# Weight tiles with 68 moving columns as one 128-column product, and a transfer queue that does not wait for the cache pages

## The chip, the cores and the metric

The kernel runs on all 8 cores of one Trainium2 chip. The metric is device time in microseconds (us) of the slowest core; before the change it is 364.05 us, the median of 3 runs (361.42 to 365.15).

## The reference

One layer of a decoder is computed for two groups of tokens with the same weights: a prompt of 512 tokens, and 8 samples of 4 new tokens each with 1024 tokens of past. All is float32.

```
h  = rmsnorm(x, norm1_g);  z = h @ w_in       # q,k,v,f of the forgetting attention, q,k,v of the window attention, two gates
A  = forgetting attention: 8 heads x 64, QK norm, logits plus a cumulated sum of log sigmoid(f + b_f), causal
B  = dilated sliding window: 8 heads x 64, QK norm and rotary, patterns (128,1), (512,4), (2048,16)
m  = sigmoid(g_fox) * (A @ w_o_fox) + sigmoid(g_dsw) * (B @ w_o_dsw)
x  = x + m @ w_out
x  = x + (silu(u @ w_gate) * (u @ w_up)) @ w_down,   u = rmsnorm(x, norm2_g), hidden 2816
```

The samples read their past keys, values and log-forget values through a page table (8 pages of 128 positions for each sample), and the window attention reads a window buffer of 1024 positions. Returned are the outputs of both groups, the new keys, values and log-forget values, and the shifted window buffers.

## The kernel before

Each core owns 64 of the 512 prompt tokens and one sample with its 4 new tokens. These 68 columns (`OW`) are the moving side of everything that is computed for a core's own tokens. Keys and values of all 512 + 4 tokens are computed on every core, in a split precision (a rounded part and a rest, three passes; lines 858 and 919).

The work on TensorE is one stream in program order. `JOBS` (a list of jobs in the order in which TensorE does them) is: the first branch's keys, its queries (the first q job), transposes of the norm factors, the forget column, values, the first gate job, then the second branch's keys, queries, second gate job, values, and the third and fourth gate jobs. The prompt's first three score products (lines 809 and 811) stand ahead of the third gate job. The attention of the own prompt tokens follows, then the sample's attention. The fourth gate job is laid in quarters between the sample's steps: tile 0 ahead of the transposed probabilities, tile 1 behind the sample's value products, tiles 2 and 3 after the last transposes. Then come the two output projections (`attended`, 64 tiles for both branches), `w_out` (`merged`, 64 tiles), gate and up (`normed`, 22 units of 16 tiles; behind the first unit stand 8 products of line 1068 for the mean of squares, with a 128x128 constant as weights and 68 moving columns), and down (`hidden`, 8 outputs of 22 tiles).

Every product with 68 moving columns except line 1068 goes through one helper, `narrow` (lines 786 to 791): the weight tile is 128x128, and the helper makes two matmuls of it, 64 weight columns each, into PSUM partitions 0 to 63 and 64 to 127. Line 790 is the `mm` in it. The tiles are 64 in the two q jobs, 128 in the four gate jobs, 64 for `attended`, 64 for `merged`, 352 for gate and up and 176 for down.

Weights come in units of 128 rows by 2048 floats (1 MB; 0.7 MB for down) over SyncE's queue into ring places; `unit(n)` waits until the products of the unit that held the place before are done. The places are 8 until the feed-forward part, and 16 in it, 8 of them on memory that the earlier parts used. What is behind a wait in this queue waits too.

The eight cache pages are gathered by GpSimd (line 414) once the second branch's values are done, since the pages lie where the rounded inputs were: `wait_block_used(pool, VDW)`. GpSimd then adds prefix sums page by page (line 421), each after its page has landed, and copies the log-forget values (line 423, `pre_ok`); TensorE waits for `pre_ok` ahead of line 969. The sample's window keys and values, `dk` (1.28 MB) and five `dv` (0.26 MB each), go to the place of the rounded weights and behind it; SyncE's queue (lines 363 to 371) waits for all eight pages first:

```
            for n in range(NPG):
                sp.wait_ge(cache_in[n], 16)
            sp.dma_start(dkT, dk).then_inc(dsw_in, 16)
```

Behind dk and dv stand the units 22 and 23 (the last two of the output projections), 24 and 25 (first two of `w_out`), the first four of gate and up, and so on.

Of the kernel before, what the change touches and what calls it, by code (L numbers as in the profile page):

```python
# [27 lines left out]
NPG = PAST // PAGE  # L28
# [11 lines left out]
KF, QF, VF, GA0, KDW, QDW, GA1, VDW, GB0, GB1 = range(10)  # L40
# [30 lines left out]
def program(nc, x, x_own, win, wo, wx, ff, dn, par, cst1, cst2, csel, cpage, pages, table, dk, dv, sk, sv,  # L71
# [4 lines left out]
    with ctx:  # L76
# [150 lines left out]
        cache_in = [sem(f"page_in{n}") for n in range(NPG)]  # L227
# [75 lines left out]
        def wait_block_used(eng, blk):  # L303
            eng.wait_ge(main_ps, job_no[LAST_JOB[blk]] + 1)
# [17 lines left out]
        def _(sp):  # L322
# [38 lines left out]
            sp.dma_start(win_v, sv[DS:PAST]).then_inc(win_stored, 16)  # L361
            for n in range(RING, U_WO + 2):
                unit(n)
            for n in range(NPG):
                sp.wait_ge(cache_in[n], 16)
            sp.dma_start(dkT, dk).then_inc(dsw_in, 16)
            for c in range(NDW):
                sp.dma_start(dvr[c], dv[c]).then_inc(dsw_in, 16)
# [415 lines left out]
        def _(pe):  # L784
            mm = nc.tensor.matmul

            def narrow(out, w_, x_, start, stop):

                for g in range(0, 128, 64):
                    i = mm(out[g:g + 64], w_[:, g:g + 64], x_, start=start, stop=stop)  # L790
                return i
            pe.wait_ge(c1_in, 16)

            def keep_clock(n, b=7):
# [84 lines left out]
            for j, job in enumerate(JOBS[0:-1]):  # L879
# [21 lines left out]
                elif kind == "q":  # L901
# [5 lines left out]
                    for m in range(4):  # L907
                        for k in range(KT):
                            i = narrow(bank[b][:, m * OW:m * OW + OW], w_whole(n0 + k // 4, k % 4)[:, m * 128:m * 128 + 128], xo[:, k],
                                   start=(k == 0), stop=(k == KT - 1))  # L910
                    i.then_inc(main_ps, 1)
                elif kind == "v":
# [4 lines left out]
                    for n, (a, e) in enumerate(PASSES):  # L917
                        for k in range(KT):
                            i = mm(bank[b][0:m], xpart[e][:, k, t * 128:t * 128 + m], w_part(blk[br], k)[a],  # L919
                                   start=(n == 0 and k == 0), stop=(n == 2 and k == KT - 1))  # L920
# [5 lines left out]
                elif kind == "f":  # L926
                    pe.wait_ge(wfl_ok, 1)
                    for n, (a, e) in enumerate(PASSES):
                        for k in range(KT):
                            for hf in range(2):  # L930
                                i = mm(bank[b + hf][0:H, 0:HN], wfs[:, a, k], xpart[e][:, k, hf * HN:hf * HN + HN],  # L931
                                       start=(n == 0 and k == 0), stop=(n == 2 and k == KT - 1))
# [6 lines left out]
                else:  # L939
# [3 lines left out]
                    for c in range(4):  # L943
                        out = bank[b][0:H, 128 * c:128 * c + 128]
                        i = mm(out, lf[:, c], ntri, start=True, stop=(c == 0))
                        if c:
                            i = mm(out, lf[:, 0] if c == 1 else lq[:, c - 2], ones_neg, start=False, stop=True)
# [5 lines left out]
            for n in range(2 * NP + 3):  # L953
# [3 lines left out]
                if 2 <= n < 2 * NP + 2:  # L957
# [4 lines left out]
                    for c in range(4):  # L962
                        i = nc.tensor.transpose(bank[3 + m % 2][:, c * 128:c * 128 + 128], P[m % 3][:, c * 128:c * 128 + 128], ident)  # L963
# [9 lines left out]
                if n >= 3:  # L973
# [5 lines left out]
                    for c in range(4):  # L979
                        for j in range(2):  # L980
                            i = mm(bank[5 + m % 2][64 * j:64 * j + 64, 0:OWN], vr[:, br, c, c0 + 64 * j:c0 + 64 * j + 64], PT[m % 2][:, c, 64 * j:64 * j + 64],  # L981
                                   start=(c == 0), stop=(c == 3))
# [25 lines left out]
            for br in range(2):  # L1008
                n, S = (NPG, NDW)[br], (SF, SD)[br]
# [180 lines left out]
```

## Time and profile before

| | |
|---|---|
| median of 3 runs | 364.05 us (361.42 to 365.15) |
| span of the profiled execution, core 3, first to last instruction | 355.9 us |
| time of the profiled execution itself | not recorded apart from its span; the median of the runs is 8.15 us above the span |
| spans of the 8 cores | 351.8 to 355.9 us |
| TensorE matmul busy | 295.3 us (83%), 4553 records |
| ScalarE, VectorE, GpSimd busy | 113.7, 94.1, 23.7 us |
| HBM read and written | 79.26 MB, 5.02 MB |

A record is one entry of the trace for one instruction on an engine. PE is TensorE's matmul and PEld its weight load; DVE is VectorE, ACT ScalarE, POOL GpSimd, SP (SPq) SyncE and its queue. "L790" is line 790 of the kernel. The clock is TensorE's granted clock as a share of 2.4 GHz; 0.5 is 1.2 GHz. In the chain of waits, which is followed back from the last instruction, "issue" is time in which an engine waited for nothing that the profile shows. "x127" is a count of records.

### The profile page before, as it was taken

Reading aid. Unit: us, or ns where it says so; the run is one execution under the profiler, and the core shown is the slowest. Engines: PE = TensorE matmul, PEld = TensorE weight load, DVE = VectorE, ACT = ScalarE, POOL = GpSimd, SP = SyncE. Lnnn points to the kernel's source line nnn. Section 1 sums busy time; section 2 is a strip of 40 time slices with the busy share of each in tenths; the row PEclk is TensorE's granted clock in tenths of the full one; section 3 lists DMA queues with packets and bytes.
Section 4 is the critical chain, followed back from the end, with each engine's and each line's share of the span. In section 5 each row is a group of like instructions: output and inputs, shape, how many; then the busy total and the mean of one; then the engine's idle time right before and its main releaser. Section 6 shows DMA issues by size and latency. Waiting matters only on the chain.

```text
span 355.9 us, 9843 instructions; the slowest of 8 cores (351.8 to 355.9 us)
## 1 busy us (share of the span) xinstructions
PE 295.3 (83%) x4553; PEld 247.9 (70%) x4553; DVE 94.1 (26%) x207; ACT 113.7 (32%) x185; POOL 23.7 (7%) x45
## 2 busy tenths in 40 slices
PE   0689955999989998999979999777778658585897
PEld 0389954788589997787337647677778658585797
DVE  0893233310051457300131722011012111221200
ACT  3666675440321669411022614600140000000000
POOL 2135000010000000100351000000000000000000
PEclk9999996999999999899968999969898896989999
DMA  7999999791094019900399599999999999997600
GB/s 166 314 326 336 369 155 163 152 339 52 13 300 163 2 61 325 315 12 0 26 220 290 183 284 339 332 343 341 339 344 341 328 313 325 326 342 254 201 21 18
DMA packets 14793, 80.73 MB, mean 227 GB/s; under 512 B 2964, under 2 KB 3284, under 8 KB 8160
## 3 DMA queue, kind: packets, MB, share of 16 engines
q1 hardware_dynamic: 11568, 74.73, 67.1%
q0 software_dynamic: 1184, 4.23, 4.3%
q10 hardware_dynamic: 2000, 1.15, 2.1%
q8 instruction: 35, 0.57, 0.7%
q14 instruction: 6, 0.05, 0.1%
HBM read 79.26 MB, written 5.02 MB: 237 GB/s over the span
## 4 chain that ended last, share of the span: by engine, by line
PE 72%; issue 13%; DVE 8%; ACT 4%; DMA 3%; SPq 0%; ACTq 0%
PE psum L790 30%; PE psum L919 16%; PE psum L858 11%; PE psum L838 3%; DMA x_whole<-x 3%; DVE w_rest L600 3%; PE psum L809 3%; DVE x_rest L610 2%; PE psum L931 2%; PE psum L811 1%; ACT w_rounded L439 1%; PE psum L963 1%; PE psum L981 1%; DVE x_squared L607 1%; PE psum L1000 1%
## 5 line engine op out<-in xcount | busy, mean ns | idle before, releaser
L790 PE MATMUL psum<-normed,unit_place 128*64 128x68 f32 x1408 | 53.1, 244 | 21.0 <-issue 20.9
L790 PEld LDWEIGHTS psum<-normed,unit_place 128*64 128x64 f32 x1408 | 51.3, 157 | 22.7 <-issue 22.3
L790 PE MATMUL psum<-x_own_normed,unit_place 128*64 128x68 f32 x768 | 28.1, 236 | 10.6 <-issue 10.2
L790 PEld LDWEIGHTS psum<-x_own_normed,unit_place 128*64 128x64 f32 x768 | 26.2, 148 | 6.3 <-issue 5.4
L600 DVE TENSOR_TENSOR w_rest<-unit_place,w_rounded 128x2048 fp32r<-128x2048 f32 x8 | 18.3, 2287 | 31.0 <-ACT w_rounded L439 30.9
L584 ACT ACTIVATE ffn_sigmoid<-ffn_gate_and_up 128x68 f32<-128x68 f32 x22 | 5.6, 259 | 62.9 <-DVE ffn_gate_and_up L771 62.9
L790 PE MATMUL psum<-hidden,unit_place 128*64 128x68 f32 x704 | 21.3, 223 | 1.7 <-issue 1.7
L790 PEld LDWEIGHTS psum<-hidden,unit_place 128*64 128x64 f32 x704 | 21.1, 137 | 1.9 <-issue 1.9
L771 DVE TENSOR_TENSOR ffn_gate_and_up<-psum,rstd 128x136 f32<-128x136 f32 x22 | 6.5, 299 | 59.4 <-PE psum L790 53.8
L919 PE MATMUL psum<-w_rounded,x_rounded 128*128 128x512 f32 (+1 forms) x80 | 21.9, 418 | 0.0
L919 PE MATMUL psum<-w_rest,x_rounded 128*128 128x512 f32 (+1 forms) x80 | 20.2, 395 | 0.0
L919 PE MATMUL psum<-w_rounded,x_rest 128*128 128x512 f32 (+1 forms) x80 | 20.2, 394 | 0.0
L858 PE MATMUL psum<-x_rounded,w_rounded 128*128 128x258 f32 x128 | 17.9, 292 | 1.2 <-ACT w_rounded L439 0.7
L858 PE MATMUL psum<-x_rounded,w_rest 128*128 128x258 f32 x128 | 17.3, 285 | 1.6 <-DVE w_rest L600 1.6
L858 PEld LDWEIGHTS psum<-x_rounded,w_rounded 128*128 128x128 f32 x128 | 16.3, 190 | 3.1 <-ACT w_rounded L439 2.0
L919 PEld LDWEIGHTS psum<-w_rounded,x_rounded 128*128 128x128 f32 (+1 forms) x80 | 14.4, 180 | 5.4 <-issue 0.5
L858 PEld LDWEIGHTS psum<-x_rounded,w_rest 128*128 128x128 f32 x128 | 16.1, 189 | 2.0 <-DVE w_rest L600 2.0
L708 DVE CUSTOM_DVE_ANT_0 probs<-psum,consts_masks 128x512 f32<-128x512 f32 x8 | 5.5, 691 | 44.7 <-PE psum L811 42.1
L858 PE MATMUL psum<-x_rest,w_rounded 128*128 128x258 f32 x128 | 17.0, 283 | 0.0
L919 PEld LDWEIGHTS psum<-w_rest,x_rounded 128*128 128x128 f32 (+1 forms) x80 | 13.4, 167 | 5.2
L919 PEld LDWEIGHTS psum<-w_rounded,x_rest 128*128 128x128 f32 (+1 forms) x80 | 13.4, 167 | 5.2 <-issue 0.2
L858 PEld LDWEIGHTS psum<-x_rest,w_rounded 128*128 128x128 f32 x128 | 16.1, 189 | 0.0
(205 smaller groups left out, 368.9 us busy)
## 6 DMA issues: line engine op xcount, KB each, us to landing
unit_place<-ff SPq DMA_DIRECT2D x22, 1024.0 KB, 22.0
unit_place<-win SPq DMA_DIRECT2D x20, 1024.0 KB, 17.3
unit_place<-dn SPq DMA_DIRECT2D x16, 704.0 KB, 10.6
unit_place<-wo SPq DMA_DIRECT2D x4, 1024.0 KB, 12.1
unit_place<-wx SPq DMA_DIRECT2D x4, 1024.0 KB, 15.2
x_whole<-x SPq DMA_DIRECT2D x4, 516.0 KB, 11.5
win_k<-sk SPq DMA_DIRECT2D x1, 2040.0 KB, 38.3
win_v<-sv SPq DMA_DIRECT2D x1, 2040.0 KB, 50.9
```

The lines of the kernel that those rows point to most:

```text
L439: nc.scalar.copy(wh[:, q % 2], ring_raw[place_of(n)]).then_inc(wh_ok, 1)
L584: nc.scalar.activation(sg[:, m % 2], gu[:, m % 2, 0], ACT.Sigmoid).then_inc(sg_ok, 1)
L600: V.tensor_tensor(ring_rest[s], ring_raw[s], wh[:, q % 2].bitcast(f32), ALU.subtract).then_inc(wl_ok, 1)
L610: V.scalar_tensor_tensor(xl[:, k], xs[:, k], g1[:, k:k + 1], xh[:, k].bitcast(f32), ALU.mult, ALU.subtract).then_inc(xl_ok, 1)
L708: step.done(V.tensor_tensor_reduce(P[n % 3], score_bank(n), pmask[n // NP], 1.0, NEG, ALU.add, ALU.max, mx[n % 3]))
L771: V.tensor_tensor(gu[:, m % 2], bank[m % 4][:, 0:2 * OW].rearrange("p (e n) -> p e n", n=OW), rstd2.rearrange("p (a n) -> p a n", a=1).to_ ...
L790: i = mm(out[g:g + 64], w_[:, g:g + 64], x_, start=start, stop=stop)
L809: i = mm(score_bank(n), QB[:, n], kT[:, n, 0:TP], start=True, stop=(n >= NP))
L838: i = mm(bank[b + hf][:, 0:n], w_, src[:, hf * HN:hf * HN + n], start=True, stop=True)
L858: i = mm(bank[bank_of(j) + hf][:, 0:HN], w_part((KF, KDW)[br], k)[a][:, m * 128:m * 128 + 128], xpart[e][:, k, hf * HN:hf * HN + HN], star ...
L919: i = mm(bank[b][0:m], xpart[e][:, k, t * 128:t * 128 + m], w_part(blk[br], k)[a], start=(n == 0 and k == 0), stop=(n == 2 and k == KT - 1))
L931: i = mm(bank[b + hf][0:H, 0:HN], wfs[:, a, k], xpart[e][:, k, hf * HN:hf * HN + HN], start=(n == 0 and k == 0), stop=(n == 2 and k == KT ...
```

## The change

The helper makes one matmul of the whole 128x128 weight tile in place of two of 64 columns. SyncE's queue waits, ahead of dk, for the second branch's value products (the ones that last read the memory that dk is written to) in place of all eight pages.

```diff
             for n in range(RING, U_WO + 2):
                 unit(n)
-            for n in range(NPG):
-                sp.wait_ge(cache_in[n], 16)
+            wait_block_used(sp, VDW)
             sp.dma_start(dkT, dk).then_inc(dsw_in, 16)
             for c in range(NDW):
                 sp.dma_start(dvr[c], dv[c]).then_inc(dsw_in, 16)
...
             def narrow(out, w_, x_, start, stop):

-                for g in range(0, 128, 64):
-                    i = mm(out[g:g + 64], w_[:, g:g + 64], x_, start=start, stop=stop)
-                return i
+                return mm(out, w_, x_, start=start, stop=stop)
```

## Rows read from the trace of the kernel before

**Rows 1.** Cores: span in us and mean granted TensorE clock of the slowest.
```profile
core 3: 355.9 us, clock 0.933
```

**Rows 2.** The page: busy us per engine, and DMA's busy tenths by slice.
```profile
PE 295.3 (83%) x4553; PEld 247.9 (70%) x4553; DVE 94.1 (26%) x207; ACT 113.7 (32%) x185; POOL 23.7 (7%) x45
...
DMA  7999999791094019900399599999999999997600
```

**Rows 3.** Chain of waits, of all engines: start us, length us, what.
```profile
38.06 0.87 PE psum L838 x4
...
49.52 7.62 issue
...
57.41 2.02 PE psum L838 x4
...
272.92 4.00 PE psum L790 x127
276.92 3.12 issue
...
333.93 19.64 PE psum L790 x617
```

**Rows 4.** Waits, whole span: who waited for what; total us, times, longest.
```profile
PE psum L790 <- issue: 39.6, 18, 7.6
```

**Rows 5.** DMA queues of the page: packets, MB, share of 16 engines.
```profile
q8 instruction: 35, 0.57, 0.7%
```

**Rows 6.** Windows: length, busy us and count per engine, clock, DMA share, GB/s.
```profile
181.50:191.00 9.50, 7.21 (x130) 6.80 (x130) 1.41 (x5) 0.92 (x3) 2.89 (x8) 0.68 0.97 280
227.40:254.80 27.40, 20.01 (x520) 19.39 (x516) 3.53 (x8) 3.21 (x4) 0.00 (x0) 0.84 1.00 341
254.80:330.50 75.70, 54.68 (x1427) 52.92 (x1427) 14.46 (x63) 10.20 (x27) 0.00 (x0) 0.88 0.96 320
330.50:353.60 23.10, 21.33 (x712) 21.04 (x708) 2.65 (x13) 0.26 (x1) 0.00 (x0) 1.00 0.24 77
```

**Rows 7.** Line 790, the down products: duration ns min/median/max, first and last start.
```profile
L790 PEld LDWEIGHTS psum<-hidden,unit_place x704: 133/137/137, 330.4 to 353.3; 128*64 128x64 f32 x176
L790 PE MATMUL psum<-hidden,unit_place x704: 219/223/273, 330.5 to 353.3; 128*64 128x68 f32 x176
```

**Rows 8.** The same view for line 1068.
```profile
L1068 PEld LDWEIGHTS psum<-h_squared,consts_first x16: 186/192/192, 257.7 to 259.4; 128*128 128x128 f32 x16
L1068 PE MATMUL psum<-h_squared,consts_first x16: 219/275/327, 257.7 to 259.4; 128*128 128x68 f32 x16
```

**Rows 9.** Windows view of line 1068 alone, TensorE.
```profile
257.80:259.40 1.60, 1.60 (x15) 1.00 0.98 348
```

**Rows 10.** Chain of waits between attention and gate and up.
```profile
241.73 0.45 DVE merge_parts L755
...
242.80 1.96 PE psum L790 x59
...
257.77 1.93 PE psum L1068 x16
```

**Rows 11.** Timeline: start us, length us, engine, line, operation; in brackets the idle before.
```profile
100.09 2.28 DVE L600 TENSOR_TENSOR w_rest<-unit_place,w_rounded 128x2048 fp32r<-128x2048 f32 x1
...
142.99 0.75 PE L838 MATMUL psum<-qk_squared,consts_first 128*128 128x272 f32 x2 [2.03 <-ACT qk_rstd L463]
```

**Rows 12.** Timeline of the stretch of the page gathers.
```profile
196.92 0.33 SPq L366 DMA_DIRECT2D dsw_sample_keys<-dk  x1
197.17 0.31 POOL L423 COPY logf_pages<-fox_pages 128x64 f32<-128x64 f32 x1
...
204.32 0.43 PE L969 MATMUL psum<-consts_masks,logf_pages 128*64 128x128 f32 x2
```

**Rows 13.** Windows: DMA while the pages arrive, all engines.
```profile
174.00:178.00 4.00, 4.00 (x9) 1.33 (x8) 1.19 (x4) 0.47 (x2) 2.95 (x3) 0.95 0.77 59
...
194.00:198.00 4.00, 4.00 (x45) 2.56 (x43) 2.49 (x11) 2.61 (x8) 0.91 (x4) 1.00 0.32 128
```

## The prediction, made before the changed kernel was run

> **What bounds the kernel now.** I read the clocks first: the slowest core, core 3, spans 355.9 us [rows 1]. The median of the runs shown is 364.05 us, so 8.15 us lie outside the span; I leave them alone and add my sum to both. Of the page, the busy lines matter next: TensorE is busy for 83% of the span and no other engine above 32%, and DMA is at nine tenths from 222 us until the down projection [rows 2]. Two candidates, then: TensorE and the transfers. The chain of waits decides between them: it is TensorE line 790 (the narrow products) in bursts of about 127 records, broken by pieces called "issue" [rows 3]. In the list of waits, line 790 waits on "issue" for 39.6 us, 18 times, and on no transfer of weights worth a row [rows 4]. While such a wait lasts, all that TensorE has asked for is there, except its own instructions. The instruction queue moved 0.57 MB in 35 packets [rows 5]; divided by TensorE's 9106 loads and matmuls [rows 2] this is some 63 bytes for each, and one packet for some 260 of them. A narrow record is one load and one matmul, so 128 records are one packet. I read the waits as TensorE outrunning its instruction supply while data fills the queues: bursts of 4.0 us in a cycle of 7.1 us [rows 3]. In the down projection, with DMA at 0.24, the same stream has no such waits: 656 records in 19.63 us [rows 3, 6]. This reading is inferred, not shown.
>
> **One 128-column product instead of two of 64.** A float32 product leaves two records in the trace, so a weight tile now costs four (2 halves x 2), and after the change two. Price now: 19.63 us / 656 = 29.9 ns a record, 119.7 ns a tile [rows 3]. Starts lie 30 ns apart though a load lasts 137 ns and a matmul 223 ns [rows 7]: the two column halves work beside each other.
>
> Price after: line 1068 is just this form (float32, 128x128 weights, 68 moving columns), 8 products in 16 records. Their starts run from 257.7 to 259.4, 15 steps, so 113 ns a record [rows 8], at clock 1.00 [rows 9]. Below, 15 records in 1.60 us give 107 ns [rows 9]; above, its 1.93 us in the chain for 16 records give 121 ns [rows 10]. I take 113: it is the pace inside the stream, without its ends. A tile then costs **226 ns** (214 to 241) against 119.7. Why so much for half the records: line 838, with 258 columns, takes 0.87/4 = 217 ns a record [rows 3], 0.84 ns a column, so 68 columns need only 57 ns; the rest to 113 is the load, 192 ns long at 128 columns against 137 at 64 [rows 7, 8].
>
> The Trainium skill (TensorEngine Tiling (Array Packing), Theoretical Speedup) gives up to 2x for a stationary side of at most 64 columns cut into column tiles. By it, undoing the cut would make 119.7 into 239 ns, and the last three stages 656 x 0.013 = 8.5 us longer than by the row; the row stays nearer to this case, and shows a factor of 1.9.
>
> With the halves go half the instructions, and with a packet lasting 128 x 113 ns = 14.5 us, longer than the 7 us cycle, the "issue" waits in the narrow stages should go. The three last stages [rows 6]:
> - Attended and merged, 128 tiles: 28.9 us, plus the pause of 1.1 us for merging (241.73 to 242.80 [rows 10]): 30.0 against 27.4, **+2.6**.
> - Gate and up, 352 tiles: 79.6, plus line 1068's 1.9 [rows 10] and a pause like the one for merging, 1.0: 82.5 against 75.7, **+6.8**. What becomes late next if stalls go is data: a unit of 1.05 MB at 320 GB/s [rows 6] needs 3.3 us, and TensorE uses it in 16 x 0.226 = 3.6. The transfers stay ahead, behind a ring of 16 places.
> - Down, 176 tiles: 39.8 against 23.1, **+16.7**. Nothing hides this: no transfer and no fetch held this stage, and VectorE only adds the tail.
>
> Sum from 227.4 on: +26.1.
>
> Before it, 192 tiles (two q jobs, four gate jobs). The first q job takes a burst of 4.0 us and then 7.62 of "issue", and line 838 behind it 2.02 where the same four records elsewhere take 0.87 [rows 3]. After: 32 x 0.226 = 7.2, and 0.87: -5.5. This is given back. The first gate job stands beside the rounding of the next weights: VectorE ends its second rest at 102.37 [rows 11], and the products that need it start behind that. With 7.2 us in place of 4.0 TensorE itself is last there, and of the 5.5 some 2.8 us are left. The second q and gate jobs cost 2 x 3.2 = 6.4, less the 2.0 us that TensorE waits behind them for ScalarE [rows 11]. The third gate job fills most of 181.5 to 191.0 with stalls and a clock of 0.68 [rows 6]; after, it takes 7.2 and some 1.5 for the low clock, about 0.6 less than now. So -2.8 + 4.4 - 0.6 = **+1.0**. Of the last gate job, the quarters 0 and 1 lie beside softmax and scaling on the other engines and I cost them at nothing (1.8 us each against 1.0; if that cover is gone, 1.6 together). The last half is exposed: 16 x (0.226 - 0.120) = **+1.7**.
>
> **SyncE's queue not waiting for the pages.** Now dk and the five dv start at 196.92, when the last page has landed, and two wo units and two wx behind them [rows 12]. After, dk, dv and the wo units may start at 174, beside GpSimd's eight page gathers, and the two wx once the third gate job is done, near 192. Gain: TensorE waits for none of these [rows 4], and DMA is busy there from the start (0.77 already from 174 to 178) [rows 13], its only quiet stretch lying at the end, so nothing moves the end: 0. Cost: the pages share the engines with 1.28 + 1.28 + 2.1 = 4.7 MB, at 341 GB/s [rows 6] 13.7 us of work, later 2.1 MB more. The prefix sums follow the pages one by one, their copy is done at 197.5, and line 969 needs it at 204.32 [rows 12]: 6.8 us of slack. Between ends: pages untouched, 0; pages pushed by all of it and by the wx, 13.7 + 6 - 6.8 = 12 us late. Behind line 969 stand the last value products, the sample scores, and everything else on TensorE. I take the middle, **+6**, having no row that tells how the queues share.
>
> Sum: 1.0 + 1.7 + 6 + 26.1 = +34.8. Span 391, time 364.05 + 34.8 = **399 us**.
>
> **Rivals.**
> 1. *The wide load hides.* If loads ran under the matmuls, a tile would cost 2 x 57 = 114 ns, stage three 20.1 us (-3.0), and the two stages before would go at the transfers' pace: 22 units x 3.3 = 72.6 (-3.1) and, attended and merged at 128 x 0.114 + 1.1 = 15.7 or, by their data, nearer 22, some -5. The pages' +6 and the first q job's -5.5, kept, nearly cancel: about **353**, faster. For it: the 18 issue waits of 39.6 us are real, and half the instructions would remove them. Against it: line 1068, the same form, at 113 ns. It decides once a tile costs less than about 175 ns: then 656 x 0.051 = 33 us of the 34.8 are gone. The Trainium skill (TensorEngine Tiling (Array Packing), Restrictions and Gotchas) has column tiling exclude fast weight load, so that undoing it could bring a fast load back; the same notes (TensorE: Matmul & The Clock Gate, Weight-path perf modes) restrict it to inputs other than FP32, and line 1068's 192 ns load agrees. Chance 0.07.
> 2. *Clock.* The wide stream's matmuls fill only 57 of 113 ns. If the clock were granted at 1.2 instead of 2.4 GHz over it a tile would cost some 450 ns and the 656 add 147 us: above 500. Against it: line 1068 ran at 1.00 [rows 9], and so did the attention between 194 and 198, where TensorE's short products wait on one another [rows 13]. Chance 0.04.
> 3. *A smaller loss,* 370 to 384: the tile at its low end, the pages on time, and more of the first q job's 5.5 us kept than I leave. Chance 0.09.
> 4. *The parts cancel,* within 1%: a tile near 185 ns. Chance 0.04.
>
> That the edit does not reach the stream is no rival here: every narrow product goes through the one helper, and line 1068 shows the wide form in use.
>
> The forecast has 0.76. Its own ends: 656 x 12 ns = 8 us below and 656 x 15 = 10 above for the tile, 6 either way for the pages: 385 to 415. Another microsecond or so below for what the first q job keeps: **384**; the top I cut at **411**, since both high ends together are unlikely. Anything above 1% (which is about what a measurement of this kernel can tell from no change) and slower: 0.76 + 0.09 + 0.04 = 0.89, faster 0.07, same 0.04.
>
> **What would show it.** Line 790 as 128*128 with starts 113 ns apart and half the records; 39 to 40 us for the down stage at clock 1.00; about 3.6 us a unit in gate and up without "issue" pieces; dk issued at 174 to 176; line 421's last sum after 203. Wrong if starts in down lie below 90 ns, if "issue" waits persist, or if the pages still land by 198.

## The result and the profile after

The changed kernel takes 398.49 us (median of 4 runs, 396.51 to 401.16) where the kernel before, beside it, takes 363.16 (361.42 to 365.15). The ratio is 1.099 (95% interval 1.091 to 1.107): 10% slower. The profiled execution took 396.51 us with a span of 394.7 us, 1.8 us apart. In some executions of any of these kernels the cores of one die show a lower granted clock than the others and the time is some per cent longer; ratios, and times where nothing else is said, are of the other executions.

The page after, with the lines that answer [rows 2] and [rows 5]:

```profile
span 394.7 us, 6447 instructions; the slowest of 8 cores (391.1 to 394.7 us)
...
PE 360.0 (91%) x2857; PEld 320.2 (81%) x2857; DVE 94.1 (24%) x207; ACT 114.0 (29%) x185; POOL 23.7 (6%) x45
...
PEclk9999999999999999999965799999999999999999
DMA  7999996926600674029997291999999986651000
...
q8 instruction: 22, 0.36, 0.4%
```

TensorE's records have gone from 4553 to 2857, its busy time has risen from 295.3 to 360.0 us, and the instruction packets have fallen from 35 to 22. A clear hole stands in the busy tenths of the engines near the middle (slices 21 and 22 of 40), with the clock at 0.5 to 0.7 in it and just behind it; DMA is busy across most of it.

The narrow products after, against [rows 7] (the helper's line is 788 here, and the lines behind it have numbers lower by three, so that line 969 is 966):

```profile
L788 PEld LDWEIGHTS psum<-hidden,unit_place x352: 192/192/192, 352.9 to 392.1; 128*128 128x128 f32 x176
L788 PE MATMUL psum<-hidden,unit_place x352: 275/275/275, 352.9 to 392.1; 128*128 128x68 f32 x176
```

352 records start between 352.9 and 392.1, 351 steps, so 111.7 ns a record and 223.4 a tile. The windows of the three last stages, against [rows 6]:

```profile
243.20:272.10 28.90, 28.69 (x258) 28.58 (x257) 3.53 (x8) 3.21 (x4) 0.00 (x0) 1.00 0.91 288
272.10:352.80 80.70, 80.58 (x722) 80.44 (x721) 14.49 (x63) 10.32 (x27) 0.00 (x0) 1.00 0.86 292
352.80:392.40 39.60, 39.59 (x355) 39.45 (x354) 2.65 (x12) 0.26 (x1) 0.00 (x0) 1.00 0.08 27
```

Busy time fills the stages: the "issue" waits are gone, the clock is 1.00 throughout, and the length is the tiles' price, with two short pauses. The chain of waits shows where else time went, against [rows 3, 10]:

```profile
46.95 7.09 PE psum L788 x64
54.05 0.92 PE psum L835 x4
...
61.67 27.89 PE psum L916 x120
...
99.31 11.76 PE psum L855 x96
...
144.83 27.87 PE psum L916 x120
...
182.16 34.09 DMA fox_pages<-table,page_rows
...
216.87 0.69 PE psum L966 x2
...
230.40 1.93 PE psum L788 x16
...
237.70 1.93 PE psum L788 x16
...
278.04 114.36 PE psum L788 x1024
```

The first q job (7.09 us) has no wait behind it and values start at 61.67; before, after the 7.62 us wait, they started at 67.19. Behind the values the chain leaves TensorE for GpSimd's gathers, and from 182.16 it is 34.09 us of page transfer. The wait itself, in the list of waits (total us, times, longest):

```profile
PE psum L966 <- POOL logf_pages L422: 17.6, 1, 17.6
```

And GpSimd's work on the pages (the same columns as [rows 7]):

```profile
L420 POOL TENSOR_TENSOR logf_page_prefix<-logf_page_prefix,fox_pages x8: 199/201/361, 187.0 to 216.3; 128x8 f32<-128x8 f32 x8
L422 POOL COPY logf_pages<-fox_pages x1: 233/233/233, 216.6 to 216.6; 128x64 f32<-128x64 f32 x1
```

The last page sum comes at 216.3 (before: just ahead of 197.17), and TensorE, free since 199.26 (216.87 - 17.61), waits 17.6 us. The timeline of SyncE's queue, against [rows 12], shows what the diff says:

```profile
172.72 0.33 SPq L365 DMA_DIRECT2D dsw_sample_keys<-dk  x1
173.09 4.09 SPq L367 DMA_DIRECT2D dsw_sample_values<-dv  x5
177.23 1.31 SPq L345 DMA_DIRECT2D unit_place<-wo  x2
186.13 0.91 SPq L345 DMA_DIRECT2D unit_place<-wx  x2
```

Between the two profiled spans (core 3 before and core 7 after; 355.9 and 394.7, +38.8 us) the time divides so, by the start of the same products:

| stretch | before | after | difference |
|---|---|---|---|
| up to the place of line 969 (TensorE ready for it) | 204.3 | 199.3 | -5.1 |
| waiting there for the page sums | 0 | 17.6 | +17.6 |
| from there to the attended stage | 23.1 | 26.3 | +3.2 |
| attended and merged | 27.4 | 28.9 | +1.5 |
| gate and up | 75.7 | 80.7 | +5.0 |
| down, to the end of the span | 25.4 | 41.9 | +16.5 |

The first row compares two single cores, and it misleads: core 3 was the last of the eight to reach line 969 before, core 7 one of the first after. All eight cores are set side by side under the first experiment. In the third row 1.8 of the 3.2 us are low clock right behind the page wait. The same 61 records, from line 969 to the sample's first score product, in the windows view after and before:

```profile
216.87:221.96 5.09, 5.09 (x61) 4.21 (x61) 1.28 (x2) 1.01 (x3) 0.00 (x0) 0.52 0.01 3
204.32:207.64 3.32, 3.26 (x61) 2.62 (x61) 1.61 (x3) 1.70 (x6) 0.00 (x0) 1.00 1.00 244
```

### The profile page after: what moved, and what is told of

Same layout as the page of the kernel before. It is cut to its first block, busy times and chain, and to the rows that moved or that the text cites. A ratio compares the mean times of both kernels' runs of the same rounds, so it can differ in the third digit from the quotient of the medians.

```text
span 394.7 us, 6447 instructions; the slowest of 8 cores (391.1 to 394.7 us)
## 1 busy us (share of the span) xinstructions
PE 360.0 (91%) x2857; PEld 320.2 (81%) x2857; DVE 94.1 (24%) x207; ACT 114.0 (29%) x185; POOL 23.7 (6%) x45
## 4 chain that ended last, share of the span: by engine, by line
PE 80%; DMA 12%; DVE 4%; POOL 2%; issue 1%; ACT 1%; SPq 0%; POOLq 0%
PE psum L788 46%; PE psum L916 14%; PE psum L855 10%; DMA fox_pages<-table,page_rows 9%; DMA unit_place<-win 3%; PE psum L835 3%; POOL fox_pages L413 2%; PE psum L928 1%; DVE w_rest L599 1%; PE psum L1020 1%; PE psum L997 1%; PE psum L978 1%; DVE x_rest L609 1%; DVE x_squared L606 1%; DVE x_squared L603 1%
## 5 line engine op out<-in xcount | busy, mean ns | idle before, releaser
L788 PE MATMUL psum<-normed,unit_place 128*128 128x68 f32 x704 | 79.2, 275 | 0.1
L788 PEld LDWEIGHTS psum<-normed,unit_place 128*128 128x128 f32 x704 | 78.8, 192 | 0.3 <-DVE normed L762 0.3
L788 PEld LDWEIGHTS psum<-x_own_normed,unit_place 128*128 128x128 f32 x384 | 43.7, 192 | 1.7 <-issue 1.0
L788 PE MATMUL psum<-x_own_normed,unit_place 128*128 128x68 f32 x384 | 44.2, 275 | 0.4 <-ACT sample_new_values L490 0.4
L788 PE MATMUL psum<-hidden,unit_place 128*128 128x68 f32 x352 | 39.5, 275 | 0.0
L788 PEld LDWEIGHTS psum<-hidden,unit_place 128*128 128x128 f32 x352 | 39.4, 192 | 0.0
L916 PE MATMUL psum<-w_rounded,x_rounded 128*128 128x512 f32 (+1 forms) x80 | 20.6, 399 | 0.0
L855 PE MATMUL psum<-x_rounded,w_rounded 128*128 128x258 f32 x128 | 19.5, 310 | 1.0 <-ACT w_rounded L438 1.0
L855 PEld LDWEIGHTS psum<-x_rounded,w_rounded 128*128 128x128 f32 x128 | 17.8, 207 | 3.1 <-ACT w_rounded L438 2.6
L855 PE MATMUL psum<-x_rounded,w_rest 128*128 128x258 f32 x128 | 17.2, 284 | 0.6 <-DVE w_rest L599 0.6
L916 PEld LDWEIGHTS psum<-w_rounded,x_rounded 128*128 128x128 f32 (+1 forms) x80 | 13.4, 167 | 5.0 <-issue 0.5
L966 PE MATMUL psum<-consts_masks,logf_pages 128*64 128x128 f32 x2 | 0.7, 444 | 17.6 <-POOL logf_pages L422 17.6
## 6 DMA issues: line engine op xcount, KB each, us to landing
unit_place<-ff SPq DMA_DIRECT2D x22, 1024.0 KB, 17.2
```

Of the source, the lines that this page charges most:

```text
L788: return mm(out, w_, x_, start=start, stop=stop)
L855: i = mm(bank[bank_of(j) + hf][:, 0:HN], w_part((KF, KDW)[br], k)[a][:, m * 128:m * 128 + 128], xpart[e][:, k, hf * HN:hf * HN + HN], star ...
```

## The experiments

Where nothing else is said an experiment starts from the kernel before; spans are of the slowest core of its profile. The chips differ somewhat, so each time stands beside the kernel before on the same chip. Some were timed in one or two executions only; this is said where it is so.

**The two parts alone.** The wide product alone (SyncE's queue waits for the pages):

```diff
-                for g in range(0, 128, 64):
-                    i = mm(out[g:g + 64], w_[:, g:g + 64], x_, start=start, stop=stop)
-                return i
+                return mm(out, w_, x_, start=start, stop=stop)
```

> The wide product alone; SyncE's queue waits for the pages as before. If the page wait of 17.6 us in the changed kernel comes from the queue's order alone, line 969's wait for the page sums is gone and about 17 us come off: 381 us, pages' last sum near 196. Rival: the pages are late because TensorE now reaches that point 5 us earlier (199 instead of 204); then some 3 to 5 us of wait remain at most and the rest of the 17 us is the queue, so 384. Rival: the queue's order is harmless and the pages were slow for another reason: 397.

Measured: ratio 1.071 (1.049 to 1.092), 386.75 to 391.19 us where the kernel before gave 361.99 to 365.93. The last page sum came at 197.1 and TensorE waited for no page, on any core. So the wait is the queue's doing. But only some 11 of the 17.6 us came off (387.67 us in the median for 398.49), where 17 had been expected, and the cores of this run differ by up to 9 us (spans and mean clocks):

```profile
core 4: 385.9 us, clock 0.969
...
core 7: 376.7 us, clock 0.995
```

The windows view from 177 to 201 us (the third gate job and the first attention heads), of core 4:

```profile
177.00:201.00 24.00, 24.00 (x101) 18.52 (x100) 4.16 (x14) 4.05 (x12) 6.46 (x15) 0.53 0.84 210
```

And of core 7:

```profile
177.00:201.00 24.00, 23.42 (x244) 17.33 (x243) 10.03 (x34) 10.50 (x29) 5.62 (x15) 1.00 0.82 231
```

Same kernel, same 24 us: core 4 gets a clock of 0.53 and finishes 101 records, core 7 gets 1.00 and 244. In the changed kernel four cores had such a spell of low clock too (core 5, 178 to 196, clock 0.50), but there the page wait lay behind it and swallowed it: core 5 waited 4.9 us for the pages, core 7, without the spell, 17.6. All eight cores, in us from the span's start, with the mean in brackets:

| | before | wide product alone | changed kernel |
|---|---|---|---|
| TensorE ready for line 969 | 192.5 to 204.3 (198.8) | 197.0 to 209.8 (205.3) | 198.3 to 209.1 (203.5) |
| its wait there for the page sums | 0 to 3.3 (0.7) | 0 | 4.9 to 17.6 (11.3) |
| start of the attended stage | 221.5 to 228.8 (225.1) | 225.2 to 234.4 (230.5) | 239.6 to 243.2 (241.4) |
| end of the span | 351.8 to 355.9 (354.6) | 376.7 to 385.9 (381.9) | 391.1 to 394.7 (392.8) |

This is why 11 us came off and not 17: without the page wait most cores are held back by the slow third gate job, to 205.3 in the mean. The landing of the pages, at nearly the same time on all cores, sets the pace of the changed kernel. The table also shows what the queue's order was meant to give: before, TensorE waited for dv ahead of line 1000 on cores 4, 5 and 7 (0.6, 3.5 and 4.9 us), and after on none.

The queue's order alone:

```diff
-            for n in range(NPG):
-                sp.wait_ge(cache_in[n], 16)
+            wait_block_used(sp, VDW)
```

> The queue's order alone, with two 64-column products as before. If the transfers ahead of the pages set their landing, the last page sum comes at about 216 again and TensorE waits 216.9 - 204.3 = 12.5 us for it; behind it the narrow stages keep their issue waits, so the time is 363 + 12 = 375 us. If the earlier weights give something back in gate and up (units landing sooner), 368 to 372. Rival, that the change of order only hurts together with the wide product: 363.

Measured: ratio 1.032 (1.017 to 1.047), 374.09 to 375.22 us, about +12 as expected. The timeline of TensorE on core 2 of its profile, where it waits 12.30 us; on the other cores of that execution, which took 379.9 us, the wait is 10.4 to 19.8 us:

```profile
206.28 0.65 PE L962 MATMUL psum<-consts_first,probs 128*128 128x128 f32 x4 [0.52 <-DVE probs L715]
219.24 0.69 PE L968 MATMUL psum<-consts_masks,logf_pages 128*64 128x128 f32 x2 [12.30 <-POOL logf_pages L422]
```

The parts add up: 0.071 + 0.032 = 0.103 against 0.099 for both, which is closer than the intervals of the two parts (0.02 and 0.015 to either side) can show.

**Which bytes delay the pages.** The changed kernel, with the pages awaited between dv and the wo units:

```diff
             for c in range(NDW):
                 sp.dma_start(dvr[c], dv[c]).then_inc(dsw_in, 16)
+            for n in range(NPG):
+                sp.wait_ge(cache_in[n], 16)
```

> The changed kernel, but after dk and dv (2.6 MB, at the changed place) SyncE's queue waits for the eight pages before the wo and wx units (4.2 MB). If the bytes that stand beside the pages set their landing, the last page sum, 197 with nothing beside them and 216 with all 6.8 MB, comes at about 197 + 19.2 x 2.6 / 6.8 = 204, and TensorE, there at 199, waits some 6 us: 386 to 388 in a run where the changed kernel gives 398. Rival: the two queues share by turns and the pages suffer as long as anything at all stands there, dk and dv with their large rows above all: above 210. Rival: only the wx units, which come late, hurt: 198.

GpSimd's page sums (count, duration, first and last start), on core 0, which is the slowest, and on core 1:

```profile
L422 POOL TENSOR_TENSOR logf_page_prefix<-logf_page_prefix,fox_pages x8: 201/202/205, 192.2 to 206.9; 128x8 f32<-128x8 f32 x8
...
L422 POOL TENSOR_TENSOR logf_page_prefix<-logf_page_prefix,fox_pages x8: 199/200/203, 183.2 to 198.7; 128x8 f32<-128x8 f32 x8
```

Core 0 is no measure of the sharing: it issued its first gather at 179.08, where the other seven did so from 171.9 to 173.7. Counted from each core's own first gather to its last page sum:

| beside the pages | run | eight cores, us | mean |
|---|---|---|---|
| nothing new | wide product alone | 23.5 to 25.0 | 24.2 |
| dk and dv, 2.6 MB | this one | 25.6 to 29.8 | 28.1 |
| dk, dv, wo and wx, 6.8 MB | the changed kernel | 40.2 to 42.7 | 41.4 |
| the same | the queue's order alone | 40.5 to 42.0 | 41.3 |

So the bytes beside the gathers delay them, but not in proportion: dk and dv, 38% of the bytes, bring 3.9 of the 17.2 us, where 6.6 would be in proportion; the wo and wx units bring the rest. Why a byte of theirs weighs more is not shown. The time, 390.69 in one run, is 3 above the expectation because of core 0 alone: it began its gathers some 6 us late, its granted clock was 0.5 from 184 to 201 us, and TensorE came to line 969's place at 212.8, after the pages. The spans of the other cores are 381.0 to 384.2 us, with 1.8 us more 383 to 386, at the expectation's lower end or below it.

**Is "issue" the supply of instructions?** Four products of 32 columns:

```diff
-                for g in range(0, 128, 64):
-                    i = mm(out[g:g + 64], w_[:, g:g + 64], x_, start=start, stop=stop)
+                for g in range(0, 128, 32):
+                    i = mm(out[g:g + 32], w_[:, g:g + 32], x_, start=start, stop=stop)
```

> Four products of 32 columns for a tile in place of two of 64, the queue's order as before; twice the instructions of the kernel before on the narrow tiles. If the issue waits are TensorE's instructions arriving late, the cycle of about 7.1 us for each 128 records in gate and up stays and there are twice as many records: 352 x 8 = 2816 records, 22 cycles, 156 us in place of 75.7; over the whole kernel +110 us or more. If the waits are for the weights' data instead, gate and up stays near 76 us. In down, where data is quiet, a tile should stay near 120 ns if four loads of 32 columns run beside each other, and fall to no less than 114; 8 records of 15 ns need a packet each 1.9 us, so that instructions may hold it there too: 30 to 50 us.

TensorE's timeline, two bursts of gate and up and one of down:

```profile
342.52 2.10 PE L790 MATMUL psum<-normed,unit_place 128*32 128x68 f32 x128 [2.89 <-issue]
346.96 3.27 PE L790 MATMUL psum<-normed,unit_place 128*32 128x68 f32 x127 [2.35 <-issue]
...
422.53 2.10 PE L790 MATMUL psum<-hidden,unit_place 128*32 128x68 f32 x128 [1.90 <-issue]
```

The windows of the two stages:

```profile
310.40:411.70 101.30, 60.57 (x2847) 56.01 (x2839) 14.48 (x63) 10.31 (x27) 0.00 (x0) 0.83 0.63 214
411.70:453.00 41.30, 23.16 (x1424) 21.34 (x1417) 2.65 (x12) 0.26 (x1) 0.00 (x0) 1.00 0.10 29
```

Measured: 457.48 us in one run, +95 to the kernel before (362.18 in the median), where +110 or more had been expected. Gate and up took 101.3 us (156 expected), down 41.3. In down DMA is at 0.10 and no weights are short, yet bursts of 127 or 128 records (2.10 us, 16.4 ns each, 131 ns a tile) are separated by 1.9 us "issue": 11 packets' worth in 41.3 us, 3.75 us for each. Over the kernel TensorE waits on "issue" for 117.4 us, 52 times, where it was 39.6 us and 18 times. Data cannot be the cause there. The cycle is not a constant, though, and here the expectation missed: in gate and up it is 101.3 / 22 = 4.6 us at a DMA share of 0.63, against 7.1 us at 0.96 in the kernel before. The instruction queue is served by the same 16 engines as the data [rows 5], and its pace is lower in the stages in which these are fuller. The kernel before has a second sign of the same: where a burst of gate and up ran in part at the low clock, it took 5.62 us instead of 4.00 and the wait behind it 1.46 instead of 3.12 (bursts at 280.04 and 272.92 of its chain; the clock was 0.5 from 280 to 284), so that the cycle of 7.1 us stayed. TensorE's own pace did not matter to it.

**What a wide record costs.** The wide product with 34 moving columns in down, which leaves half of the columns of the down projection out (the queue's order as before):

```diff
-                        i = narrow(bank[4 + m % 4][:, 0:OW], ..., hid[:, e * (MF // 2) + k],
+                        i = narrow(bank[4 + m % 4][:, 0:34], ..., hid[:, e * (MF // 2) + k, 0:34],
```

> The wide product, the queue's order as before, and in down only 34 of the 68 moving columns are multiplied; this leaves half of the columns of the down projection out. Down takes 39.2 us at 68 columns, 223 ns a tile. If a record costs the longer of load and matmul (the load, about 112 ns), it stays at 39.2 us. If it costs their sum (57 for the matmul and 55 for the rest), a record falls to 83 ns and down to 29.5 us.

Windows within down, core 5:

```profile
353.00:380.00 27.00, 27.00 (x128) 27.00 (x128) 0.69 (x3) 0.00 (x0) 0.00 (x0) 0.50 0.00 1
```

TensorE's timeline of the stage:

```profile
343.01 73.53 PE L789 MATMUL psum<-hidden,unit_place 128*128 128x34 f32 x352
```

The stage took neither time: down lasted 73.5 us and the profiled execution 420.66 us (the other one, 441.73), where the wide product alone gave 387.67. The granted clock fell to 0.50, which is 1.2 GHz, shortly after down began and stayed there on all eight cores nearly to its end, with TensorE busy without a gap. A record then takes 213 ns: on core 5, 283 start between 355.8 and 415.9 us. With 68 columns, in the wide product alone, the same stage had 1.00 and 112 ns; the columns are all that differs. On the question that was asked the run does answer. Core 1 kept the clock for the stage's first 4 us:

```profile
344.00:348.00 4.00, 4.00 (x39) 4.00 (x38) 0.92 (x5) 0.26 (x1) 0.00 (x0) 1.00 0.60 183
```

40 of its products start between 343.7 and 348.0, 39 steps, some 110 ns a record. The sum would have had 83 ns, and 52 records. The other side was tried too, 102 columns in the changed kernel; the 34 more are not used and the last products read shifted columns, so the down sum is another one than the reference's:

```diff
-                            pe.wait_ge(hid_ok, e * (MF // 2) + k + 1)
+                            pe.wait_ge(hid_ok, min(MF, e * (MF // 2) + k + 2))
+                        h0 = min((e * (MF // 2) + k) * OW, MF * OW - 102)
-                        i = narrow(bank[4 + m % 4][:, 0:OW], ..., hid[:, e * (MF // 2) + k],
+                        i = narrow(bank[4 + m % 4][:, 0:102], ..., hid.rearrange("p k n -> p (k n)")[:, h0:h0 + 102],
```

> The changed kernel with 102 moving columns in place of 68 in down (the 34 more are the neighbour's columns and are not used, and the last products read shifted columns, so that the down sum is not the reference's). A record's matmul then fills 102 x 0.84 = 86 ns. If a record costs the longer of load and matmul, it stays at 112 ns and down at 39.2 us. If it costs a sum (57 + 55 at 68 columns), it becomes 141 ns and down 49.5 us. The clock should stay at 1.00 here, since the array does more and not less than with 68.

The down products, duration and first and last start:

```profile
L788 PE MATMUL psum<-hidden,unit_place x352: 275/275/303, 358.5 to 397.8; 128*128 128x102 f32 x176
```

358.5 to 397.8 for 352 records: 112 ns, as with 68 columns. With 34, 68 and 102 columns a record costs 110, 112 and 112 ns at the full clock: its price is the load's, and the matmul lies beside it. The Trainium skill (TensorE: Matmul & The Clock Gate, LDWEIGHTS) puts a load at its columns divided by 1.2 in ns, 107 for 128 columns; the 112 ns seen at the full clock lie 5% above it. At a clock of 0.50 the 213 ns seen are twice that figure, and the measurement decides.

The wide product in down alone:

```diff
-                               start=(e == 0 and k == 0), stop=(e == 1 and k == MF // 2 - 1))
+                               start=(e == 0 and k == 0), stop=(e == 1 and k == MF // 2 - 1), wide=True)
```

> The kernel before with the wide product in the down projection alone. If the tile's price is the same wherever it stands, down takes 39.2 us where it takes 23, and nothing ahead of it changes: +16, 378 where the kernel before gives 362. If the price seen in the changed kernel hung on the wide stream ahead of it (clock, ring or transfers), down is nearer 30.

Its chain of waits:

```profile
329.58 39.47 PE psum L789 x352
```

39.47 us for down, and 373.12 us in one run beside 358.01: +15.1, where 16 had been expected. The price does not hang on the wide stream ahead of it.

**Where the wide form pays.** If instructions limit the narrow stages and loads the wide ones, a mixture should beat both. Wide in the first q job and the third gate job only:

```diff
+                                   start=(k == 0), stop=(k == KT - 1), wide=job == ("q", 0))
...
+                                   start=(k == 0), stop=(k == KT - 1), wide=JOBS[j] == ("g", 2))
```

> The kernel before, with the wide product in the first q job and the third gate job alone (64 of the 848 tiles), all others in two parts, the queue's order as before. If the instructions' supply makes the waits there, the first q job ends 5.5 us earlier (the changed kernel's gain by line 919's start), nothing gives it back, and the third gate job adds 0 to 2: 5 to 7 us off, 357 where the kernel before gives 363. Rival: what is won in front is waited for at the pages or at ScalarE's norm chains: within 1% of before, 360 to 364.

Measured: no verdict; one execution to compare, 359.88 us beside 362.44 and 362.72, is too few (the profiled one took 357.23). The pages landed some 6 us earlier (copy at 191.1 on core 6 for 197.17; 188.2 to 192.1 over the eight cores), so the front's gain is real. But on core 6 TensorE came to line 969's place only at 201.8: the third gate job ran wide at a clock of 0.50. So it did on four other cores, which came at 199.5 to 201.6; the three that were spared came at 190.7 to 191.9. With half the tiles of the projections and of gate and up wide as well:

```diff
+                                   start=(k == 0), stop=(k == 2 * units - 1), wide=m % 2 == 1)
...
+ ... uT[:, k], start=(k == 0), stop=(k == KT - 1), wide=e == 0)
```

> As the last, and of the projections and of gate and up half the tiles wide (odd output tiles; the gate half of each unit), down in two parts. A unit of gate and up then holds TensorE for 8 x 0.223 + 8 x 0.120 = 2.7 us and takes 96 load and matmul pairs' worth of two-part code in place of 128 per two units, 0.75 of the instructions. If instructions bound the stage, it goes from 75.7 to about 0.75 of that or to the transfers' pace, 22 x 3.2 = 70 us, and attended and merged from 27.4 to 23: with the front's 5 in all 15 us off, 348. Rival: the weights' data bound the stage and the issue waits only stand in for it: 75 us again, and 355 to 357 for the kernel. Rival: turning between the two forms costs the stream more than it gives (32 turns of a fraction of a us in each stage): 360 or more.

Its chain of waits, two units of gate and up less a half, and down's beginning:

```profile
300.08 1.93 PE psum L789 x16
302.01 1.10 PE psum L792 x32
303.11 1.93 PE psum L789 x16
...
323.21 5.36 PE psum L792 x176
328.57 2.77 issue
```

352.30 and 352.42 us where the kernel before gave 362.44 and 362.72: 10 us faster, from two executions of each; 348 had been expected. A unit takes 1.93 + 1.10 = 3.03 us for 3.45 before, at a DMA share of 1.00 and without one "issue" wait; the first such wait stands in down (2.77 us). So the weights' data did not bound gate and up. The third gate job took 13.5 us at the low clock.

The third gate job in two parts again, and the same with the tiles ordered so that the form changes half as often:

```diff
-                                   start=(k == 0), stop=(k == KT - 1), wide=JOBS[j] == ("g", 2))
+                                   start=(k == 0), stop=(k == KT - 1))
```

> As h2, but the third gate job in two parts again; only the first q job, and half of the tiles of the projections and of gate and up are wide. In h2 that job ran wide from 172.1 to 185.5, 13.5 us at the low clock, and the clock stayed low until 196. If the wide stream keeps a low clock low where the denser one lets it rise, the job takes 5 to 9 us, the clock is back at 1.00 before 190, and line 969's place is reached near 198 instead of 203.8: 346 to 348 for the kernel. Rival: the low clock there comes from the values and scores ahead of the job and lasts whatever follows: the job then takes some 7.6 us at the low clock, the clock stays low until 196 all the same, and 350 comes out.

```diff
-                                   start=(k == 0), stop=(k == 2 * units - 1), wide=m % 2 == 1)
+                                   start=(k == 0), stop=(k == 2 * units - 1), wide=m % 4 in (1, 2))
-                for e in range(2):
+                for e in ((1, 0), (0, 1))[m % 2]:
```

> As h3, with the order of the wide and the two-part tiles laid so that like stands beside like (turns halved: one for each unit of gate and up, 22 less). In h2 a unit took 1.93 + 1.10 = 3.03 us where 16 x 0.112 + 32 x 0.030 make 2.75, so a turn costs about 0.14 us. If the stage is TensorE's, it shrinks by 22 x 0.14 = 3 us to 64.5. If it is the transfers' (22 MB at 340 GB/s is 68 us), it stays at 67 and waits for weights stand in the trace. Kernel: 1 to 4 us under h3.

The first missed badly: 365.17 to 368.09 us, ratio 1.023 (1.017 to 1.029), though TensorE came to line 969's place at 196.5 on the slowest core, near the 198 expected. The windows view of its attended and merged stages, on core 5:

```profile
220.00:253.00 33.00, 32.41 (x481) 30.45 (x480) 5.42 (x15) 5.76 (x10) 0.00 (x0) 1.00 1.00 345
```

And on core 2:

```profile
220.00:253.00 33.00, 31.20 (x287) 28.65 (x284) 2.65 (x6) 2.78 (x3) 0.00 (x0) 0.57 1.00 345
```

Core 5 (span 335.4 us) kept the clock; core 2 (365.8) had 0.57 here and stayed at 0.50 until 282. The spell began at 219 to 224 on six cores, just behind a short "issue" wait, and lasted 27 us or more through a stream without gaps. The second, in which the first unit does its up half first and waits for its inputs there, gave 346.51 to 351.12 us, ratio **0.972** (0.966 to 0.978): 10 us faster than the kernel before and some 20 under the first, where 1 to 4 had been expected. Its low spells there lasted 3 to 24 us. Two units take 2.04 + 3.72 = 5.76 us in its chain, 2.88 for one against 3.03, so a change of form costs 0.15 us. The 22 units at 2.88 us make 63: the transfers did not hold the stage at the 67 us that had been reckoned for them.

The last, with the attended stage in two parts throughout:

```diff
-                                   start=(k == 0), stop=(k == 2 * units - 1), wide=m % 4 in (1, 2))
+                                   start=(k == 0), stop=(k == 2 * units - 1), wide=units == 4 and m % 4 in (1, 2))
```

> As h4, with all tiles of the attended stage in two parts; wide are the first q job and half of the tiles of merged and of gate and up. In h4 every core had a low clock from about 220 on, for 3 to 24 us, and in h3 for 27 to 58 us, where the wide and two-part tiles alternate more finely. If wide tiles behind an issue wait are what keeps the clock low, the low spell ends within 3 to 7 us on every core, the cores' spans draw together, and the attended stage's more frequent issue waits (about 3 us) are paid back: 343 to 347 where h4 gives 348 beside a kernel before of 358. Rival: the low clock follows the issue wait itself and the transfers' load, whatever the tiles' form; then there are more such spells, and it comes out at 350 or above.

Its chain of waits, attended stage:

```profile
222.91 4.01 PE psum L792 x128
226.92 3.01 issue
229.93 4.00 PE psum L792 x127
233.93 3.03 issue
```

Measured: 348.60 to 351.18 us over all eight executions, ratio **0.969** (0.965 to 0.973) to a kernel before of 360.2 to 361.2. It is the steadiest version, and as good as the last: the "issue" waits of 3 us are back, and between 216 and 251 us every core has one or two low spells of 3 to 11 us. Neither of the two expected outcomes came whole: the long spells are gone, and the short ones are not fewer.

## Why the prediction was right, and where it was not

The time, the sign and the main term were right. The terms for the pages and for the front were far too small, those of the last stages somewhat large, and the base on which the sum was put was off; these cancelled.

**The tile's price: right.** 223.4 ns against 226 forecast (107 to 121 ns a record; 111.7 measured). Down +16.5 against +16.7. The reason given for it, "the rest to 113 is the load", read the record as matmul plus rest; the runs with 34 and 102 columns show that it is the load alone, the matmul lying beside it. Both give the same number at 68 columns. The rule of up to 2x that the prediction takes from the Trainium skill (TensorEngine Tiling (Array Packing), Theoretical Speedup) would have had 239 ns; the factor measured is 1.87. The price before, 119.7 ns, rests on 656 records in 19.63 us, and 656 is the count of TensorE's timeline; the chain in [rows 3] counts 617 in the same stretch.

**Gate and up, attended and merged: right in kind, a little large.** +5.0 and +1.5 against +6.8 and +2.6. 480 tiles at 2.6 ns less make 1.2 us of this, the rest are the pauses for merging and for the norm, taken at 1.1 and 1.0 us, of which TensorE idled 0.2 and 0.3: its next products already run in them.

**"Issue" as instruction supply: right, and no longer only inferred.** The waits vanish with half the instructions and come back threefold, in the quiet down stage too, with four products for a tile. That a packet has a fixed cycle of 7 us was wrong: 3.75 to 7.1 us by DMA's load.

**The step that failed: the pages, +6.** The mechanism was right (bytes beside the gathers, TensorE waiting at line 969), the size was not. With the wide product in both, the queue's order moved line 969 from 205.3 to 214.8 us and the attended stage from 230.5 to 241.4 (means of eight cores), **+10.9**; the medians differ by 10.8. Three things were missed. I took the middle of 0 and 12 with no row behind it; the pages came so late that the upper end was the right one (its own sum, 13.7 + 6 - 6.8, is 12.9 and not 12). The slack of 6.8 us was read on core 3 alone, the last of the eight at line 969; cores 4 and 6 already waited there for the pages, 3.3 and 2.0 us. And the low clock right behind the wait, 1.8 us on the profiled core, had no term. What the order gives back, the 0.6 to 4.9 us for dv on three cores, was put at nothing from core 3's rows too.

**The front, +1.0: too small.** Over the eight cores the wide product made TensorE reach line 969 at 205.3 instead of 198.8 us. The cores that the table of spans compares show the opposite, -5.1, and that is the choice of the cores. Of the steps forecast, the first ones were about right on these two: -5.5 at 61.67, -3.2 at 99.31 for -2.8, +0.2 at 144.83 for +1.6. The rest is the clock. Core 3 before had it at 0.5 at 143 to 147 and at 177 to 184 us, so that the values took 28.95 us for 27.87, the score products behind them 2 us more, and the third gate job 9.3 us; core 7 after kept 1.00, and the job took 7.2. I had charged 1.5 us of low clock. Of the eight cores, six had spells between 176 and 192 us before, with 3 to 10 us of low clock in all. After, four had one, with 17 to 24 us, and with the wide product alone seven did, with 3 to 24 us. In the mixed kernels the same divide stands: 14 to 27 us where this job is wide, 3 to 10 where it is in two parts. So the wide form goes with the long spells here, but which core has one is not explained. In the changed kernel it costs nothing, as the page wait lies behind it.

**The last gate job, +1.7 and nothing for two quarters: about right.** Of the +3.2 us between line 969 and the attended stage 1.8 are the low clock behind the wait. In the remaining 1.5, the quarters take 0.75 us more each and the last half 1.1, and waits beside them shrank by 1.1.

**The base.** I took 8.15 us to lie outside the span. Every execution since has 1.8 to 2.1 us there (396.51 and 394.7). So the profiled execution of the kernel before was faster, at some 358 us (an estimate: 355.9 + 1.8), than the runs in their median. The span grew by 38.8 us and the median by 35.3; my +34.8 stood on the span and met the median.

So 399 against 398.49 is closer than the working deserved, and in part luck. Up to the attended stage the forecast had +8.7 us and the eight cores show +16.3; from there on it had +26.1 and they show +21.9. The sum fell 3.4 us short of theirs (38.2; 4.0 short of the two profiled spans), and the base made up for it.

**The rivals.** The wide load does not hide (110 to 112 ns at 34, 68 and 102 columns). The clock rival, at 0.04, did not come true for the change, where the last three stages ran at 1.00, but it is no fancy: at 34 columns it does nearly throughout the stage, and in mixed streams it comes in spells. The row I held against it, short products at 1.00 from 194 to 198, did not exclude it.

## What to carry to other kernels

Price a narrow float32 product by the longer of weight load and matmul: with few moving columns, splitting the stationary side in two nearly halves the time per tile (223 to 120 ns here) until the instruction stream becomes the limit, and then the best form is a mixture, whole tiles where "issue" waits stand and halves elsewhere (0.97 of the time here). When a queue's wait is removed, ask what the transfers let loose will share the engines with, and count the slack of the waiting engine on every core, not on the slowest alone (192.5 to 204.3 us here for the same place). Put transfers that nobody is waiting for behind those that the critical chain needs.

## What the runs showed that was not expected

- With 34 moving columns against 128 loaded ones TensorE, never idle, was granted 0.50 (1.2 GHz) for nearly all of the down stage, on every core, and its records took 213 ns for 112; with 68 and with 102 columns the same stage ran at 1.00. The stage with half the columns took 34 us longer.
- A low clock can last long without a gap in TensorE's work: from 172 to 196 us around the third gate job when wide, 27 to 58 us in a mixed stream, 3 to 11 us where more of the stream is in two parts. Why one core is spared and another is not stays open, and so does why the order of forms in the attended stage mattered so much: the stage of the mixed kernel with the wide gate job had the same order of forms and at most 4 us of low clock there.
- Right behind the page wait the clock was at 0.50 on the profiled core until 222 us.
- Going from one form to the other costs 0.15 us.
